# Feed-forward gates and ups: one 512-column product for the high weights, and a two-engine sum of its halves

**Trace summary.** One profiled execution on the slowest core, in us unless ns is written; L12 is line 12 of the kernel. 1 busy time (PEld: TensorE's weight loads), 2 busy tenths in 40 slices (PEclk: granted clock), 3 DMA queues, 4 the chain that ended last, 5 costly groups with the idle time before them and its releaser, 6 DMA issues. The chain is left out here.

```text
span 3528.5 us, 66109 instructions
## 1 busy us (share of the span) xinstructions
PE 3441.2 (98%) x27753; PEld 3318.5 (94%) x27753; DVE 2448.1 (69%) x2671; ACT 1512.7 (43%) x1501; POOL 192.2 (5%) x148
## 2 busy tenths in 40 slices
PE   8999999999899999999999999999999999999999
PEld 8998899998699998699999889999999999999999
DVE  7668667666766667576767866666778666677866
ACT  4354334434534434433436333434444343354533
POOL 0000003000000000000000000000341000025100
PEclk9999999999999999999999999999999999999999
DMA  6543294554254554155454335455444545544454
GB/s 246 184 179 120 92 240 169 201 185 151 73 201 167 193 189 150 63 184 189 179 186 172 120 107 192 167 200 181 168 140 158 193 168 201 186 172 143 156 191 166
DMA packets 98920, 592.62 MB, mean 168 GB/s; under 512 B 25684, under 2 KB 26836, under 8 KB 27736
## 3 DMA queue, kind: packets, MB, share of 16 engines
q1 hardware_dynamic: 97280, 586.34, 47.5%
q10 hardware_dynamic: 1496, 4.20, 0.3%
HBM read 588.40 MB, written 2.11 MB: 167 GB/s over the span
## 5 line engine op out<-in xcount | busy, mean ns | idle before, releaser
L425 PE MATMUL prod<-xh,high 128*128 128x256 f32 x5752 | 1621.4, 282 | 16.6 <-DVE low L1586 13.5
L426 PE MATMUL prod<-xl,high 128*128 128x256 f32 x5752 | 1619.4, 282 | 0.0
L1571 DVE TENSOR_TENSOR low<-raw,high 128x2048 fp32r<-128x2048 f32 x537 | 1254.0, 2336 | 525.6 <-ACT high L1123 523.2
L427 PE MATMUL prod<-xh,low 128*128 128x256 f32 x5752 | 1615.1, 281 | 0.0
L1123 ACT ACTIVATE high<-raw 128x2048 fp32r<-128x2048 f32 x550 | 1049.7, 1911 | 966.0 <-PE prod L427 516.4
L425 PEld LDWEIGHTS prod<-xh,high 128*128 128x128 f32 x5752 | 1088.7, 189 | 35.5 <-issue 27.9
L426 PEld LDWEIGHTS prod<-xl,high 128*128 128x128 f32 x5752 | 1087.6, 189 | 0.7
L427 PEld LDWEIGHTS prod<-xh,low 128*128 128x128 f32 x5752 | 1088.0, 189 | 0.0
L426 PE MATMUL acc<-ends,high 128*128 128x256 f32 x2112 | 593.2, 281 | 0.0
L427 PE MATMUL acc<-ends,low 128*128 128x256 f32 x2112 | 591.1, 280 | 0.0
L425 PE MATMUL acc<-ends,high 128*128 128x256 f32 x2112 | 588.4, 279 | 0.0
(11 more groups left out here) (224 smaller groups left out, 2781.2 us busy)
## 6 DMA issues: line engine op xcount, KB each, us to landing
raw<-stream SPq DMA_DIRECT2D x550, 1024.0 KB, 4.8
work<-rpb SPq DMA_DIRECT2D x16, 256.0 KB, 12.6
work<-bias_shifted ACTq DMA_DIRECT2D x2, 1024.0 KB, 4.9
cst<-consts SPq DMA_DIRECT2D x1, 1050.0 KB, 11.5
x<-x_in SPq DMA_DIRECT2D x1, 1024.0 KB, 5.0
raw<-stream SPq DMA_DIRECT2D x2, 512.0 KB, 7.4
work<-bias_by_distance ACTq DMA_DIRECT2D x2, 512.0 KB, 4.6
bias_shifted<-work ACTq DMA_DIRECT2D x1, 1024.0 KB, 6.3
```

Of the source, the lines that this page charges most:

```text
L425: nc.tensor.matmul(out, wh, ah, start=start, stop=False, **kw)
L426: nc.tensor.matmul(out, wh, al, start=False, stop=False, **kw)
L427: return nc.tensor.matmul(out, wl, ah, start=False, stop=stop, **kw)
L1571: v.tensor_tensor(low[:, s % LOW, :], raw[:, s % RAW, :], high[:, s % HIGH, :].bitcast(F32), ALU.subtract).then_inc(low_ready, 1)
```

**Old kernel.**

- time, median of 3 runs: 3524.06 us (3522.36 to 3526.15)
- the profiled execution: its time, its span: 3530.3 us, 3528.5 us
- TensorE matmul busy: 3441.2 us (98%), 27753 instructions
- TensorE weight load busy (overlaps matmul): 3318.5 us (94%), 27753
- VectorE busy: 2448.1 us (69%)
- ScalarE busy: 1512.7 us (43%)
- DMA: 592.62 MB, mean 168 GB/s
- granted TensorE clock, mean: 0.985

**Reference program.**

```python
D_MODEL, SEQ, D_FF = 1024, 256, 2816
def _rms_norm(x, g):
    xf = x.astype(jnp.float32)
    y = xf * lax.rsqrt(jnp.mean(xf * xf, axis=-1, keepdims=True) + NORM_EPS)
    return (y * g.astype(jnp.float32)).astype(x.dtype)

def _swiglu(x, w_gu, w_down):
    g, u = jnp.split(x @ w_gu, 2, axis=-1)
    return (jax.nn.silu(g) * u) @ w_down
...
x = x + 0.5 * _swiglu(_rms_norm(x, ffn_norm), w_gu, w_down)   # twice in each layer
```

**Change tried.** In the loop of a feed-forward stage, a gate or up tile's high weights are multiplied with `xh` and `xl` in one product of 512 columns, whose two halves land in two separate 256-column areas of one PSUM bank. The product of the low weights with `xh` (256 columns) is added to the first area as before. A result of 256 features so takes two banks: the four banks of `prod` and `stat` become one tensor `wide`, two banks for gates and two for ups. ScalarE copies the second area to SBUF (to `gs` for the gates, `hid` for the ups), VectorE adds the first area to it, and the multiplication that took the result out of PSUM now reads SBUF. Openings, downs and mixers stay as they were.

```diff
-        xh = sb("xh", [P, KC, T], F32R)
-        xl = sb("xl", [P, KC, T], F32R)
+        xs = sb("xs", [P, 2, KC, T], F32R)
+        xh, xl = xs[:, 0], xs[:, 1]
...
-        prod = [ctx.enter_context(nc.psum_tensor(f"prod{i}", [P, 2, T], F32)) for i in range(2)]
-        stat = [ctx.enter_context(nc.psum_tensor(f"stat{i}", [P, 2, T], F32)) for i in range(2)]
+        wide = ctx.enter_context(nc.psum_tensor("wide", [P, 4, 2, T], F32))
+        prod, stat = [wide[:, 0], wide[:, 2]], [wide[:, 1], wide[:, 3]]
+        gates, ups = wide[:, 0:2], wide[:, 2:4]
...
@@ TensorE, ffn
                 def gate(out, s):
-                    return chunks(out, s, operand)
+                    for n in range(2):
+                        for k in range(KC):
+                            wh, wl = tile_of(s, n * KC + k)
+                            nc.tensor.matmul(out[:, n, :, :], wh, xs[:, :, k, :], start=(k == 0), stop=False, skip_group_check=True)
+                            last = nc.tensor.matmul(out[:, n, 0, :], wl, xh[:, k, :], start=False, stop=(k == KC - 1), skip_group_check=True)
+                    return last
...
-                        gate(prod[0], s).then_inc(slab_done, 1)
+                        gate(gates, s).then_inc(slab_done, 1)
...
-                        gate(prod[1], s + 1).then_inc(slab_done, 1)
+                        gate(ups, s + 1).then_inc(slab_done, 1)
...
@@ ScalarE, ffn
                     for u in range(2):
+                        s = s0 + 2 + 3 * u
+                        act.wait_ge(slab_done, i * TURN + (s + 1))
+                        act.wait_ge(evac, i * 4 + (base + 2 * u + 1))
+                        nc.scalar.activation(gs[:, :, :], gates[:, :, 1, :], ACT.Copy).then_inc(rest_copied, 1)
                         act.wait_ge(evac, i * 4 + (base + 2 * u + 2))
                         nc.scalar.activation(sg[:, :, :], gs[:, :, :], ACT.Sigmoid).then_inc(sig_ready, 1)
-                        for n in range(3):
-                            split(s0 + 2 + 3 * u + n + HIGH, i)
+                        split(s + HIGH, i)
+                        act.wait_ge(slab_done, i * TURN + (s + 2))
+                        act.wait_ge(hid_ready, i * 2 + (hids + u + 1))
+                        nc.scalar.activation(hid[:, :, :], ups[:, :, 1, :], ACT.Copy).then_inc(rest_copied, 1)
+                        split(s + 1 + HIGH, i)
+                        split(s + 2 + HIGH, i)
...
@@ VectorE, ffn
                         dve.wait_ge(slab_done, i * TURN + (s + 1))
-                        v.tensor_tensor(gs[:, :, :], prod[0][:, :, :], over(rstd[:, :], 2), ALU.mult).then_inc(evac, 1)
+                        dve.wait_ge(rest_copied, i * 4 + (r0 + 2 * u + 1))
+                        v.tensor_tensor(gs[:, :, :], gates[:, :, 0, :], gs[:, :, :], ALU.add).then_inc(vec_step, 1)
+                        dve.wait_ge(vec_step, i * 10 + (t0 + 5 * u + 1))
+                        v.tensor_tensor(gs[:, :, :], gs[:, :, :], over(rstd[:, :], 2), ALU.mult).then_inc(evac, 1)
...
                         low_of(s + LOW, i)
-                        dve.wait_ge(vec_step, i * 6 + (t0 + 3 * u + 2))
-                        dve.wait_ge(slab_done, i * TURN + (s + 2))
-                        v.tensor_tensor(hid[:, :, :], prod[1][:, :, :], sg[:, :, :], ALU.mult).then_inc(evac, 1)
+                        dve.wait_ge(rest_copied, i * 4 + (r0 + 2 * u + 2))
+                        v.tensor_tensor(hid[:, :, :], ups[:, :, 0, :], hid[:, :, :], ALU.add).then_inc(evac, 1)
                         low_of(s + 1 + LOW, i)
+                        dve.wait_ge(vec_step, i * 10 + (t0 + 5 * u + 3))
                         dve.wait_ge(evac, i * 4 + (e0 + 2 * u + 2))
+                        v.tensor_tensor(hid[:, :, :], hid[:, :, :], sg[:, :, :], ALU.mult).then_inc(vec_step, 1)
+                        dve.wait_ge(vec_step, i * 10 + (t0 + 5 * u + 4))
                         split_hidden(1 - u)
-                        dve.wait_ge(vec_step, i * 6 + (t0 + 3 * u + 3))
+                        dve.wait_ge(vec_step, i * 10 + (t0 + 5 * u + 5))
                         split_rest(1 - u)
```

More of the change, by code:

```diff
@@ L191, in build @@
         hid_ready = sem("hid_ready")
+        rest_copied = sem("rest_copied")
         params_loaded = sem("params_loaded")
@@ L1175, in ffn @@
                     shifted_rows()
-                base = c.now(evac)
+                base, hids = c.now(evac), c.now(hid_ready)
                 with act.Fori(0, (FI - 1) // 2) as i:
                     for u in range(2):
+                        s = s0 + 2 + 3 * u
+                        act.wait_ge(slab_done, i * TURN + (s + 1))
+                        act.wait_ge(evac, i * 4 + (base + 2 * u + 1))
+                        nc.scalar.activation(gs[:, :, :], gates[:, :, 1, :], ACT.Copy).then_inc(rest_copied, 1)
                         act.wait_ge(evac, i * 4 + (base + 2 * u + 2))
                         nc.scalar.activation(sg[:, :, :], gs[:, :, :], ACT.Sigmoid).then_inc(sig_ready, 1)
-                        for n in range(3):
-                            split(s0 + 2 + 3 * u + n + HIGH, i)
+                        split(s + HIGH, i)
[4 more added lines that the diff above has]
+                        split(s + 2 + HIGH, i)
                 c.up(evac, 2 * FI - 1)
+                c.up(hid_ready, FI)
                 c.up(sig_ready, FI - 1)
@@ L1713, in ffn @@
                     between()
-                e0, g0, t0 = c.now(evac), c.now(sig_ready), c.now(vec_step)
+                e0, g0, t0, r0 = c.now(evac), c.now(sig_ready), c.now(vec_step), c.now(rest_copied)
                 with dve.Fori(0, (FI - 1) // 2) as i:
@@ L1720, in ffn @@
                         dve.wait_ge(slab_done, i * TURN + (s + 1))
-                        v.tensor_tensor(gs[:, :, :], prod[0][:, :, :], over(rstd[:, :], 2), ALU.mult).then_inc(evac, 1)
+                        dve.wait_ge(rest_copied, i * 4 + (r0 + 2 * u + 1))
+                        v.tensor_tensor(gs[:, :, :], gates[:, :, 0, :], gs[:, :, :], ALU.add).then_inc(vec_step, 1)
+                        dve.wait_ge(vec_step, i * 10 + (t0 + 5 * u + 1))
+                        v.tensor_tensor(gs[:, :, :], gs[:, :, :], over(rstd[:, :], 2), ALU.mult).then_inc(evac, 1)
                         dve.wait_ge(sig_ready, i * 2 + (g0 + u + 1))
                         gated()
-                        dve.wait_ge(vec_step, i * 6 + (t0 + 3 * u + 1))
+                        dve.wait_ge(vec_step, i * 10 + (t0 + 5 * u + 2))
                         scale_by_token()
                         low_of(s + LOW, i)
-                        dve.wait_ge(vec_step, i * 6 + (t0 + 3 * u + 2))
-                        dve.wait_ge(slab_done, i * TURN + (s + 2))
-                        v.tensor_tensor(hid[:, :, :], prod[1][:, :, :], sg[:, :, :], ALU.mult).then_inc(evac, 1)
+                        dve.wait_ge(rest_copied, i * 4 + (r0 + 2 * u + 2))
+                        v.tensor_tensor(hid[:, :, :], ups[:, :, 0, :], hid[:, :, :], ALU.add).then_inc(evac, 1)
                         low_of(s + 1 + LOW, i)
+                        dve.wait_ge(vec_step, i * 10 + (t0 + 5 * u + 3))
                         dve.wait_ge(evac, i * 4 + (e0 + 2 * u + 2))
+                        v.tensor_tensor(hid[:, :, :], hid[:, :, :], sg[:, :, :], ALU.mult).then_inc(vec_step, 1)
+                        dve.wait_ge(vec_step, i * 10 + (t0 + 5 * u + 4))
                         split_hidden(1 - u)
-                        dve.wait_ge(vec_step, i * 6 + (t0 + 3 * u + 3))
+                        dve.wait_ge(vec_step, i * 10 + (t0 + 5 * u + 5))
                         split_rest(1 - u)
@@ L1736, in ffn @@
                 c.up(sig_ready, FI - 1)
-                c.up(vec_step, 3 * (FI - 1))
+                c.up(vec_step, 5 * (FI - 1))
+                c.up(rest_copied, 2 * (FI - 1))
                 n_prod[0] += 2 * (FI - 1)
```

**Forecast.** TensorE, issuing products without a gap at full clock, was taken to set the time in the loops. From 3524 us, 8 less for the products and 14 more for the last downs' waits gave 3530 us, range 3515 to 3541.

**Effect.** The kernel needs nearly the same time, 0.36% less.

The changed kernel took 3511.15 us (median of 20 runs, 3501.61 to 3523.69) against 3523.23 us for the kernel before (20 runs): ratio 0.9964, 95% interval 0.9957 to 0.9971. That is 0.36% faster, 12.7 us by the ratio and 12.1 us by the two medians. The forecast was 3530 us.

The account below looks back on a forecast made before the run.

Parts of the forecast that it names:

- That columns set the time, and that the removed weight loads were hidden: TensorE in the loops: time goes almost by columns, kept at 768 a tile; the one weight load removed of three was hidden.
- The saving of a wide product: Gate and up tiles: one product of 512 costs 0.2336 us against 0.2356 for two of 256; 7.7 us less in all.
- The wait ahead of the last downs: Loop's end: hidden values come some 1.3 us later, last downs wait about 1.15 us in each of 12 stages, 14 us more.
- That the longer evacuation is hidden inside the loop: VectorE and ScalarE have room in a round of about 17 us; hidden values are read a whole round later.
- The other case that it named: Loops: 5 ns saved each pair, 19 us, and under half the wait, giving 3511 us; faster by over 0.2% had chance 0.2.

**Why the prediction was wrong.**

It said 3530 us (3515 to 3541), a slowdown of some 6 us; the kernel took 3511.15 us, 12.7 us less than before by the ratio. A loop is here the stretch of one feed-forward stage from its first zeroing product to its last down; there are twelve. A product of 512 columns is called wide, one of 256 narrow.

- **That columns set the time, and that the removed weight loads were hidden: right in the main.** TensorE had no gap inside the loop before or, from the third loop on, after, and a tile of 768 columns cost 353.3 and 346.6 ns.
- **The saving of a wide product, reckoned as 2.0 ns a tile and 7.7 us in all: this term failed.** The loops saved 6.7 ns on each of 3840 tiles, 26 us, and 6 us more on 5760 products of the downs, which the forecast left out as untouched: 32 us. This has two parts. The narrow products come either 117.8 or 116.7 ns apart for a whole unbroken series; the loops of before ran at the slower distance, those of the changed kernel at the quicker one, and that is 19 us. A wide and a narrow product together take 346.6 ns, three narrow ones at the quicker distance 350.1, so 3.5 ns a tile or 13 us is the wide product's own. The forecast had compared two narrow products at the slower distance (235.6 ns) with wide ones of another stage, which came 233.6 ns apart, the same as two narrow ones at the quicker distance (233.4 ns); so its 2.0 ns was about the difference between the two distances, taken for wide products alone.
- **What showed it.** With one unused wide product added directly ahead of each loop of the kernel before, and nothing else, a loop fell from 176.28 to 174.91 us and the kernel from 3522.14 to 3511.32 us; with a narrow one in its place the loop took 176.35 us and the kernel 3523.50 us (3524.83 us for the kernel before beside it). With all wide products of the change split in two again, a loop took 177.53 us and the kernel 3544.96 us. So the main cause of the measured gain is that the wide products are worth 2.58 us of each loop (177.53 - 174.95), 31 us in all, where the forecast had 0.64 (7.7 / 12). Why a series takes one distance or the other is not shown: two of 48 loops without a wide product in them or directly ahead ran at the quicker one as well.
- **The wait ahead of the last downs, 1.15 us in each of 12 stages, 14 us: right.** The trace has 12 waits of up to 1.18 us, 14.1 us in all. They came as reckoned: ScalarE's copy of the ups delays the low part of 2.29 us, and a multiplication of 0.68 us more stands ahead of the splits. With the hidden values made ready before the next low part the waits vanished, and a loop took 173.49 instead of 174.95 us.
- **That the longer evacuation is hidden inside the loop: right in ten loops, wrong in the first two.** These took 177.64 and 179.14 us, up from 176.22 and 176.23. In both GpSimd's additions slowed VectorE. In the first, the multiplication that now reads SBUF alone took 2.17 us instead of 0.69, and TensorE then waited 1.7 us for weights. In the second, low parts took 3.40 us instead of 2.29, TensorE waited 2.3 us for weights, and the granted clock then fell to the lower level, 1.2 GHz, for 3.4 us. Against a fall of 1.33 us as in the other loops this costs 7 us, a term that was missing. Not all of it need be the evacuation's: with a single product added ahead of the loops and the old evacuation, TensorE also waited 0.6 to 0.9 us for weights in the first loop, though never in the second.
- **The other case that it named, 3511 us, by 5 ns saved for each pair of narrow products (19 us) and less than half of the wait.** It hit the measured time partly by luck: the wide products did save more, in fact 32 us, yet the last downs waited all of what was reckoned, and the first two loops cost 7 us that it did not have.

The sum as it came out in the profiled executions: 2.8 us less in a loop by the products (176.28 against 173.49 us with the wait removed), 1.5 us more by the wait (174.95 against 173.49), so 1.3 us less, or 16 us in twelve loops; the first two loops took 7 us more than that: 9.0 us less in the loops. Their spans differ by 19.5 us. The other 10.5 us lie between the loops, where the code is unchanged; there the profiled execution of before had 107 us at the lower level of the granted clock and that of after 89 us. The product of time and mean granted clock, which by an estimate takes most of that out, is 3473 us for the kernel before (3521.9 x 0.9862, 19 runs of a later comparison) and 3463 us after (3511.6 x 0.9861, 20 runs), 10 us less.

On the size of the fixed cost, the Trainium skill ("TensorE: Matmul & The Clock Gate", section "Wait — 56ns, not 53.3ns?") states about 2.5 ns for each product beyond its columns at 2.4 GHz. By that rule a wide product in place of two would save 9.6 us (an estimate: 3840 x 2.5 ns). The wide product's own part measured here, 3.5 ns, is near it; the 116.7 ns of a narrow product are above what the rule gives for 256 columns (109.2 ns, an estimate from it), and the measurement decides. On the slow stretches beside GpSimd, the Trainium skill ("SBUF — State Buffer", section "Who interferes with whom") says that only the port pair that VectorE and GpSimd share is fought over. The trace agrees in where it shows: two SBUF operands 1.7 us instead of 0.69, one PSUM operand 0.68 as ever.

**What to carry to other kernels.**

When TensorE is the bound and has no gaps, read the distance between starts over a whole series, in each stage and for each shape, before taking differences of a few nanoseconds: the same product can have two distances, and a term of 1 or 2 ns on the 17,280 products of these loops needs rows that are alike. A wide product is worth trying for what follows it too: one added ahead of each loop, with nothing else changed, gave 10.8 us, nearly as much as the whole change (12.1 us), and needed none of the copies and additions. When evacuation grows longer, look at the end of the loop, where a result is used at once, and at stretches in which another engine slows VectorE: put the chain that is waited for ahead of work that is needed later.

**What the runs showed of the hardware that was not expected.**

- Unbroken series of fp32r products of 256 columns at full granted clock started either 117.8 or 116.7 ns apart, with weight loads between; a loop of 176 us kept its distance until TensorE had a gap. An fp32r product of 512 columns directly ahead left 116.7 ns in all of twelve loops. One of 256 columns, or four bf16 products of 512, left 117.8 ns in 46 of 48 and 116.7 in two. Behind gaps both were seen, and a series could turn from either to the other (the first loops with one added product). Why, no run here shows.
- An fp32r product of 512 columns with the operand in two pieces of 256 was followed by the next after 0.23 us, no more than the value products of the kernel before, which have an unbroken operand (0.2336 us); the two pieces cost nothing that shows. Such a product and one of 256 columns in turn took 346.6 ns together, less than the two distances of unbroken series (233.6 and 116.7 ns, 350.3 in sum).
- Beside GpSimd's additions, VectorE's multiplication of two SBUF operands (128 x 512) mostly took 1.7 to 2.2 us instead of 0.69, and its addition with one operand in PSUM 0.68 us as without them.
- The mean granted clock of the runs differed between kernels whose TensorE work between the loops is the same: 0.9862 before, 0.9841 with one tile in eight wide, 0.984 with the low part later. By an estimate it is worth up to 7 us, as much as half of some of the effects above. Whether the kernels cause it is not settled.
